# Pooling chunks of four weight units run as one lagged stream, each group projection placed behind the next unit

### What is the reference?

```python
h = _rmsnorm(x, norm_pre_mix)
proj = h @ w_in                                  # (…, 5136)
qkv_in, gate, a_in, b_in, u = ...                # u: the last 1024 columns
up = jnp.concatenate([pool_buf, u], axis=1)      # 15 earlier rows, then u
c0 = cumsum of up, with a leading zero row
for i, win in enumerate((2, 4, 8, 16)):
    sl = slice(i * 256, (i + 1) * 256)
    wsum = trailing sum of win rows of up[..., sl]
    cnt = jnp.minimum(pos + 1, win)
    groups.append(wsum / cnt - cur[..., sl])
pooled = jnp.stack(groups, axis=2).astype(x.dtype)
o_b = einsum('blgc,gcd->blgd', pooled, w_pool) * pool_scale
new_pool = up[:, -15:]
mix = jnp.concatenate([o_a, o_b], axis=-1) @ w_out
```

### Which lines change?

`u_chunk` takes a function `pre` that fetches its weights, a halo mode, and a number D of extra steps between its matmuls and its eviction. A new `u_stream` makes one generator for each unit, token block and column half, 24 in all, and starts one every 4 steps of a shared interleave. The group projection of unit i stands behind the chunks of unit i + 1; the last one stands at the end. The load of unit i + 1 is issued in program order with the first chunk of unit i. The function `interleave` with its lag and `load_w` are as before. The earlier pooling halo chunks, which call `u_chunk` directly, stay as they are.

```diff
-        def u_chunk(wt, bw, j, pc, blocks, first_zero_halo, si=0):
+        def u_chunk(wt, bw, j, pc, blocks, first_zero_halo, si=0, halo_mode=None, D=0, pre=None):
+            if pre is not None:
+                wt, bw = pre()
...
                 yield
+                for _ in range(D):
+                    yield
...
-                if first:
+                if first and halo_mode != "hk":
                     V(CALL("tensor_copy", out=rw[:, 0:15], in_=halo_u[:, pc, :]), r=[b_hu], w=[brw])
                 else:
                     V(CALL("tensor_copy", out=rw[:, 0:15], in_=hk_[:, 0:15]), r=[bhk], w=[brw])
...
+        def pool_proj_gen(g, blocks):
+            pool_proj(g, blocks)
+            yield
+
+        def u_stream(blocks, lag=4, D=5):
+            wl = {}
+
+            def mk_pre(ui):
+                def pre():
+                    if ui not in wl:
+                        wl[ui] = load_w(w_in_unit(4112 + ui * 256))
+                    if ui + 1 < 4 and (ui + 1) not in wl:
+                        wl[ui + 1] = load_w(w_in_unit(4112 + (ui + 1) * 256))
+                    return wl[ui]
+                return pre
+
+            chains = []
+            for ui in range(4):
+                for bi, blk in enumerate(blocks):
+                    for j in range(2):
+                        hm = "hk" if (bi > 0 and blk[2] != "sample") else None
+                        chains.append(u_chunk(None, None, j, ui * 2 + j, [blk], False, j, hm, D, mk_pre(ui)))
+                if ui >= 1:
+                    chains.append(pool_proj_gen(ui - 1, [(0, 512), (512, 512)]))
+            chains.append(pool_proj_gen(3, [(0, 512), (512, 512)]))
+            interleave(chains, lag=lag)
...
-        for u in range(4):
-            wt, bw = load_w(w_in_unit(4112 + u * 256))
-            interleave([u_chunk(wt, bw, j, u * 2 + j, [(0, 512, "n"), (512, 512, "lastmain"), (1024, 16, "sample")], False, j)
-                        for j in range(2)])
-            pool_proj(u, [(0, 512), (512, 512)])
+        u_stream([(0, 512, "n"), (512, 512, "lastmain"), (1024, 16, "sample")])
```

### What did one profiled run look like?

The page is one execution under the profiler, slowest core; times in us unless marked ns, Lnnn a source line. Parts: engine busy times, 40 slices in busy tenths (PEclk is TensorE's granted clock), DMA queues, the critical chain, the costliest instruction groups (busy, mean ns, idle before and its releaser), DMA issues.

```text
span 3158.8 us, 53256 instructions; the slowest of 8 cores (3121.7 to 3158.8 us)
## 1 busy us (share of the span) xinstructions
PE 2239.2 (71%) x18182; PEld 1571.7 (50%) x18182; DVE 1309.7 (41%) x3104; ACT 875.8 (28%) x2317; POOL 302.9 (10%) x415
## 2 busy tenths in 40 slices
PE   2775777487776555656471394499999999999990
PEld 2334666333353245545371283265756657466570
DVE  4575555566611445656513104432413223132235
ACT  2355555444421135555400023201010010101002
POOL 1012222000000011221100000000100001000000
PEclk6896778698888766878755696699999999999995
DMA  7872011344433310111344556446445564555645
GB/s 143 107 109 49 19 40 20 92 76 79 74 57 58 69 34 21 32 28 25 57 118 115 161 67 152 123 57 71 60 58 70 61 70 57 65 68 61 74 55 203
DMA packets 335073, 233.22 MB, mean 74 GB/s; under 512 B 60340, under 2 KB 316660, under 8 KB 328230
## 3 DMA queue, kind: packets, MB, share of 16 engines
q0 software_dynamic: 226528, 113.85, 30.3%
q1 hardware_dynamic: 108281, 115.97, 12.5%
HBM read 300.43 MB, written 44.50 MB: 109 GB/s over the span
## 4 chain that ended last, share of the span: by engine, by line
PE 61%; DMA 12%; DVE 12%; issue 8%; ACT 6%; DVEq 0%; SPq 0%; ACTq 0%; POOLq 0%
PE pb L41 61%; DVE arena L41 10%; ACT arena L41 4%; DMA wbuf<-w_up 3%; DMA xt<-xall 2%; DMA arena<-st_gdn 2%; DMA sc_gate<-arena 2%; DMA xt<-y_main 1%; DMA arena<-sc_mixT 1%; DMA wbuf<-w_in 1%; ACT Sbf L41 0%; DMA arena<-st_conv 0%; DVEq L153 0%; ACT st1h L41 0%; DVE st1h L41 0%
## 5 line engine op out<-in xcount | busy, mean ns | idle before, releaser
L41 PE MATMUL pb<-hT,wbuf 128*128 128x512 bf16 (+1 forms) x5376 | 871.2, 319 | 132.9 <-ACT arena L41 51.4
L41 ACT ACTIVATE arena<-pb 128x256 bf16<-128x256 f32 (+8 forms) x1236 | 461.4, 411 | 1709.6 <-PE pb L41 1551.5
L41 PE MATMUL pb<-wbuf,arena 128*128 128x256 bf16 (+1 forms) x5760 | 658.1, 276 | 70.3 <-DMA arena<-sc_mixT 56.4
L41 PEld LDWEIGHTS pb<-hT,wbuf 128*128 128x128 bf16 x5376 | 410.4, 99 | 596.7 <-issue 200.0
L41 PEld LDWEIGHTS pb<-wbuf,arena 128*128 128x128 bf16 (+1 forms) x5760 | 554.0, 98 | 172.8 <-issue 100.0
L41 PE MATMUL pb<-arena 128*128 128x128 bf16 (+2 forms) x3200 | 368.0, 244 | 155.0 <-DVE arena L41 113.7
L41 DVE TENSOR_TENSOR arena<-arena 128x512 bf16<-128x512 bf16 (+9 forms) x399 | 188.0, 481 | 518.4 <-ACT arena L41 466.2
L41 PEld LDWEIGHTS pb<-arena 128*128 128x128 bf16 (+2 forms) x3200 | 293.4, 124 | 200.4 <-issue 195.8
L41 DVE TENSOR_TENSOR arena<-arena,pb 128x256 f32<-128x256 f32 (+1 forms) x536 | 233.6, 436 | 261.8 <-PE pb L41 256.6
L41 ACT ACTIVATE arena<-arena 128x512 f32<-128x512 f32 (+3 forms) x402 | 222.6, 557 | 165.3 <-DVE arena L41 138.7
L41 DVE CAST arena<-pb 128x256 bf16<-128x256 f32 x576 | 209.4, 418 | 63.0 <-PE pb L41 60.6
(11 more groups left out here) (154 smaller groups left out, 1493.3 us busy)
## 6 DMA issues: line engine op xcount, KB each, us to landing
wbuf<-w_in POOLq DMA_DIRECT2D x36, 1024.0 KB, 10.7
wbuf<-w_up POOLq DMA_DIRECT2D x32, 1024.0 KB, 11.8
wbuf<-w_down POOLq DMA_DIRECT2D x64, 512.0 KB, 5.9
xt<-xall SPq DMA_DIRECT2D x20, 1024.0 KB, 7.1
y_main<-arena SPq DMA_DIRECT2D x16, 1024.0 KB, 4.8
wbuf<-w_out POOLq DMA_DIRECT2D x8, 1024.0 KB, 9.6
o_gdn_s<-arena SPq DMA_DIRECT2D x4, 2048.0 KB, 9.7
arena<-sc_mixT SPq DMA_DIRECT2D x1, 4160.0 KB
```

Of the source, the lines that this page charges most:

```text
L41: ins = getattr(e, name)(*a, **kw)
```

### How long did it take before?

| | before |
|---|---|
| time, median of 2 runs | 3141.05 us (3136.92 to 3145.19) |
| the profiled execution: time, span of its slowest core | 3160.32 us, 3158.8 us |
| spans of the 8 cores | 3121.7 to 3158.8 us |
| busy over the span: PE, DVE, ACT, POOL | 71%, 41%, 28%, 10% |
| chain of work that ended last: PE, DMA, DVE, issue, ACT | 61%, 12%, 12%, 8%, 6% |
| gate units and pooling units in the slowest core's trace | about 888 to 988 us, 988 to 1080 us |

### What was predicted before the run?

It took the kernel around the pooling projection as bound by TensorE's waiting; the last projection would end near 1050 instead of 1080.3 us, 30 us less on the path, giving 3111 us, range 3099 to 3127.

### Did it help?

Change in run time: -0.48%.

| | before | with the change |
|---|---|---|
| time, median | 3144.58 us (18 runs) | 3128.68 us (19 runs) |
| ratio, 95% interval | | 0.9952 (0.9938 to 0.9966) |
| the profiled execution: time, slowest core's span | 3160.32 us, 3158.8 us | 3121.07 us, 3119.5 us |
| VectorE's pooling stage, median of the 8 cores | 83.6 us (83.1 to 84.1) | 67.6 us (66.7 to 68.7) |
| the same by TensorE, slowest core | 91.7 us | 70.8 us |

The kernel is faster by half a per cent: 0.0048 of 3144.58 us is 15 us (11 to 19). The ratio leaves out executions in which one die ran at a lower clock; the medians do not. It became 16.0 us shorter, as much as the measured gain. TensorE's stage runs from the end of unit 0's last matmuls to the first tail transpose.

A forecast was written before the change was run, and what follows sets the result against it.

The forecast's parts named there:

- which waits leave the path: Around the pooling projection: three of four TensorE gaps before the group projections leave the path; idles were 16.95, 3.65, 4.99, 7.22 us.
- The weight prefetch: Pooling units' weight loads: adds little, since they were already issued as a buffer came free, at 989.27 and 1025.34 us.
- TensorE without a stop: Pooling units: TensorE counted as continuous from 997.3 us, with 46.7 us of matmuls and three projections remaining, so 1044.
- VectorE's 14 us for the last unit: Widest-window pooling: some 14 us of VectorE per unit, from seven adds in 4.36 us, just under a unit's matmuls.
- a last wait of 2 us: Last group projection: waits 2 us for pooling and takes 3.5, ending near 1050 instead of 1080.3 us.
- the core: First group projection: starts at 1005.39 us after 16.95 us of TensorE idle, while ScalarE drains gate tiles and VectorE pools.
- The strongest way to no gain: Projection evictions wait for two store buffers ahead of chunk evictions, banks run out, TensorE stops as before: 3142 us.

### Why was the prediction half right?

**The main cause.** The forecast was 30 us less, 3111 us; the kernel gave half of that. It became faster, by 15 us of 3144.58 (ratio 0.9952, 0.9938 to 0.9966), because each group projection now stands behind the next unit's matmuls in TensorE's order and its wait for the pooling is hidden. The pooling stage of VectorE, from its first copy of the pooling units to its first copy of the tail, median of the cores, in us:

| | the two halves together | single chunks, lag 4 |
|---|---|---|
| projection behind its own unit | 83.6 (before) | 90.5 |
| projection behind the next unit | 58.0 | 67.6 (the change) |

The move alone is worth 25.6 us. The lag as it was written takes 9.6 of them back, and with the lag applied to pairs of halves the stage was 57.9, so it is the split of the pair that costs, not the lag. Where the time goes is seen when the waits that VectorE's timeline shows in brackets are taken off (medians of the cores, us; other waits are about 5 in each row):

| | stage | waits for ScalarE | VectorE's own time |
|---|---|---|---|
| before | 83.6 | 36.6 | 42.1 |
| with the change | 67.6 | 14.1 | 48.8 |
| with the change, four store buffers | 64.7 | 11.3 | 48.8 |
| with the change, the lag by pairs | 57.9 | 11.1 | 41.7 |

Of what the split of the pairs costs, about 7 us are VectorE's own time, because a chunk's instructions then wait for one another, and about 3 are longer waits for ScalarE; four store buffers remove as many without touching the order.

**Right: which waits leave the path.** The forecast took the waits ahead of three of the four projections as the gain, and the trace shows them gone. The weight prefetch was forecast to add little: the loads are still issued just after a buffer comes free, at 990.17 and 1008.30 us against 989.27 and 1025.34, and on the slowest core TensorE waits for no weights in the stage either way.

**Off by some 2 us: TensorE without a stop.** The forecast counted TensorE as continuous from 997.3 us and the third projection done by 1044; it ended at 1047.07 in a stage that began 0.9 us later. Unit 1 began earlier than forecast, at 990.99, but took 16.45 us and unit 2 16.19 instead of 14.8, with a wait of 3.10 us for a free PSUM bank between them.

**Wrong: VectorE's 14 us for the last unit, and so a last wait of 2 us.** This is the step that failed. The forecast laid the path through TensorE and had VectorE pool the widest window in 14 us, just under a unit's matmuls, so that the last projection would wait for 2 us. The 14 us came from seven adds in 4.36 us in the trace before, where the adds of two halves alternate. The change starts the halves 4 steps apart, so that a chunk's adds, each of which needs the one before, mostly have nothing between them: 0.80 us apart instead of 0.61. Two things went past the forecast. The four chunks of the widest window took 1056.62 - 1039.27 = 17.35 us, 3.35 more; with the lag by pairs they took 15.5, so the 14 us was short by itself, too. And they began late: by estimate the unit's first chunk, a quarter of matmuls that began at 1030.56 and took 14.77, was done at 1034.25, and its copy by ScalarE came 4.3 us later, at 1038.56, behind the pooling of the unit before (to 1037.16) and the projection copies with their stores. The last projection waited 9.81 us, not 2, and ended at 1060.33, not 1050. VectorE's pooling took 62.7 us in all, 993.93 to 1056.62, against TensorE's 57.7 from the end of unit 0 to the third projection: the path had moved to VectorE and the copies that feed it. The Trainium skill, in "VectorE: DVE Perf Modes", section "The DRAIN you can't avoid", has eight copies take the same time with a semaphore after each as with one after the last, and concludes that the semaphore costs nothing extra there. An add here that waits for the one just before it does cost more, 0.80 us against 0.61; for such a chain the measurement decides.

**Wrong: the core.** The forecast was read on the slowest core, whose first projection waited 16.95 us behind the gate tiles' stores; on the seven other cores that wait was 11.5 to 12.2 us. Some 5 of the 30 us forecast belonged to one core in one execution. On that core the end of the last projection moved from 1080.32 to 1060.33, 20 us; the median core gained 16. These 5 us, the 7.8 us of the last wait and the 2.2 us of TensorE make up the 15 us between forecast and gain.

**The strongest way to no gain.** It had the projection copies wait for their two store buffers until TensorE stops as before. With four buffers the stage was 2.9 us shorter, so the stores do cost a fraction of the gain, but not by stopping TensorE: its longest wait for a bank behind unit 1 was 2.5 to 3.1 us on the eight cores with two buffers and 2.4 to 3.5 with four. The stores delayed the copies that feed VectorE.

### What carries over to other kernels?

Where an in-order engine waits for the tail of its own unit's work, put that step behind the next unit's independent work; here this one move was worth 25.6 us. When a pipeline is re-cut, look at what the old order interleaved: the duration of an engine's work read from the trace before holds only as long as independent instructions still alternate on it. And take the size of a gap from several cores, not from the slowest alone.

### What did the runs show of the hardware that was not expected?

The same 526-wide f32 add of 0.70 us starts 0.61 us after the one before when the two are independent, and 0.80 us when it needs its result: seven adds of two alternating halves take 4.36 us, four adds of one chunk 3.11. The chain of waits of the changed kernel's slowest core, start and length in us, shows what lies between two dependent adds:

```profile
1049.16 0.80 DVE arena L41 x2
1049.96 0.03 issue
1049.99 0.02 DVEq L153
1050.01 0.04 issue
1050.06 0.71 DVE arena L41
```

After the first add has ended at 1049.96, 0.10 us pass in VectorE's queue and issue before the next one starts, and the overlap of 0.09 us that independent adds have is lost. The pooling has 14 such adds and multiply-subtracts in one chunk of each of the four windows, 56 in the stage; 56 times 0.19 is an estimate of 10.6 us at most, since a short copy or a 16-wide correction stands behind some of them; by VectorE's own time the split of the pairs cost 7.1 us.

Eight projection matmuls took 1.89 us inside the stream and 3.37 to 3.57 us after an idle time. TensorE was granted its full clock, the 2.4 GHz level, throughout the last unit's matmuls (1.00), and a mean of 0.64 and 0.77 of it in the idle stretch and the one after it.
